# The second prompt tile's attention moved from ahead of the output projection to behind the first tile's expert dots

### Which function is being tuned?

```python
def nsa_attend(q, ...):            # 8 query heads, 2 key/value heads of 128
    o_cmp = softmax(q . compressed keys) @ compressed values
    o_sel = softmax(q . picked keys) @ picked values
    o_win = softmax(q . window keys) @ window values
    return gate0 * o_cmp + gate1 * o_sel + gate2 * o_win
def compress_blocks(kv, cmp_pe, cmp_w1, cmp_b1, cmp_w2):   # also over all cached pages of the samples
    hid = gelu(einsum('bnlshd,slde->bnshe', blocks + pe, cmp_w1) + b1)
    return einsum('bnshe,sed->bnshd', hid, cmp_w2)
def one_block(hb):                 # experts, for 128 tokens
    eid, gate = top 16 of each of 8 heads
    act = gelu(einsum('nd,nhkd->nhk', hb, u_tab[eid]))
    return einsum('nhk,nhkd->nd', gate * act, v_tab[eid])
x = x + g1 * (mixed @ w_out)
x = x + g2 * peer_ffn(h)
```

### What was edited?

The eight turns of tile 1 leave the loop ahead of the output projection, which now waits for the eight turns of tile 0 alone. They are done after the experts of tile 0 are chosen: TensorE does them ahead of the cached pages, VectorE puts two dots into each turn. Rows of values that they need are copied by GpSimd to a place that stays; the eight gating operations of the delta part become two wider ones, and a third of the tiles of `peer_wq` lies elsewhere and is loaded by two DMAs each. Eight cached pages are asked for ahead of w1. w1 is loaded in three stages: 16 of its 64 blocks at once, 15 once VectorE has done four dots, 33 once the last turn of tile 1 is over. Gathers from number 24 on wait until all of w1 is in.

```diff
@@ dve_kv: attention of tile 0 alone
-            for i in range(N_ATT):
+            for i in range(HEADS):
+                dve_att_scale(dve, i)
 ...
-                if i + 2 < N_ATT:
-                    tops(i + 2)
-                if i >= HEADS:
-                    dve_o_gate(dve, i - HEADS)
+                if i + 2 < HEADS:
+                    dve_att_tops(dve, i + 2)
+                if i == 4:
+                    dve.wait_ge(sem("o_normed"), HEADS)
+                    dve.wait_ge(sem("z_ready"), 1)
+                    dve_o_gate(dve, 0, P)
+                if i == 0:
+                    dve.wait_ge(sem("state_out"), 16)
                 if i >= 1:
-                    move(i - 1)
-            move(N_ATT - 1)
+                    dve_att_move(dve, i - 1)
+            dve_att_move(dve, HEADS - 1)
@@ pe_out
-            pe.wait_ge(sem("o_moved"), N_ATT)
-            pe.wait_ge(sem("delta_mixed"), HEADS)
+            pe.wait_ge(sem("o_moved"), HEADS)
+            pe.wait_ge(sem("delta_mixed"), 1)
@@ new, called first in pe_window
+        def pe_late_att(pe):
+            pe.wait_ge(sem("keyscores"), HEADS)
+            pe.wait_ge(sem("rows_out"), 8)
+            pe.wait_ge(sem("rows_kept"), 4)
+            pe_att_scores(pe, HEADS)
+            pe_att_scores(pe, HEADS + 1)
+            pe_ids(pe, 0)
+            pe.wait_ge(sem("ids_ready"), 1)
+            for i in range(HEADS, N_ATT):
+                if i + 2 < N_ATT:
+                    pe_att_scores(pe, i + 2)
+                pe_att_turn(pe, i)
+                if i > HEADS:
+                    pe_att_out(pe, i - 1)
+            pe_att_out(pe, N_ATT - 1)
@@ dve_window
+            dve_att_tops(dve, HEADS)
+            dve_att_tops(dve, HEADS + 1)
             dve_ids(dve, 0)
             dve_dots(dve, 0, 0, 4)
             dve_gates(dve, 0)
             dve.sem_inc(sem("work_clear"), 1)
-            dve_dots(dve, 0, 4, SLOTS)
+            for i in range(HEADS, N_ATT):
+                n = 4 + 2 * (i - HEADS)
+                dve_att_scale(dve, i)
+                if i + 2 < N_ATT:
+                    dve_att_tops(dve, i + 2)
+                dve_dots(dve, 0, n, n + 1)
+                if i > HEADS:
+                    dve_att_move(dve, i - 1)
+                dve_dots(dve, 0, n + 1, n + 2)
+            dve_att_move(dve, N_ATT - 1)
+            dve_dots(dve, 0, 20, SLOTS)
@@ sp_cmp
-            for n in range(4):
+            for n in range(8):
                 load_cmp(sp, n)
-            for n_, (to, s, l0, l1) in enumerate(w1_parts):
-                if n_ == len(w1_parts) - 1:
+            sp.dma_start(w2.rearrange("p (s d) -> p s d", s=2), io["cmp_w2"][0].rearrange("s e d -> e s d")).then_inc(sem("w1_back"), 16)
+            for to, s, l0, l1, stage in w1_parts:
+                if stage == 1:
                     sp.wait_ge(sem("work_clear"), 1)
+                if stage == 2:
+                    sp.wait_ge(sem("o_mm_att"), N_ATT)
                 sp.dma_start(to, io["cmp_w1"][0, s, l0:l1].rearrange("l d e -> d l e")).then_inc(sem("w1_back"), 16)
@@ pe_cmp, ahead of the pages
+            pe.wait_ge(sem("score_read"), N_ATT)
+            pe.wait_ge(sem("pt_moved"), N_ATT)
@@ pool_gather
+                if e == 24:
+                    pool.wait_ge(sem("w1_back"), 16 * (len(w1_parts) + 1))
```

More of the change, by code:

```diff
@@ L937, in old @@
             return r
-        w2b, hpart, hidp, ckTp, cvp, cmpk = old(256), old(256), old(32), old(16), old(256), old(2 * CMP * 17)
+        w2b, hpart, hidp, ckTp, cvp, cmpk = old(256), old(256), old(32), pT[:, 4752:4768], pT[:, 4768:5024], old(2 * CMP * 17)
         egb, krows, vrow = old(64), [old(P), old(P)], old(P)
@@ L996, in dve_o_norm, with dve_o_gate @@
                 dve.tensor_tensor(mix3[:, 8 + h, :], mix3[:, 8 + h, :], bank(4 + h % 4)[:, 0:TC], ALU.mult).then_inc(sem("o_normed"), 1)
[L998 to L1001, removed]
+        def dve_o_gate(dve, lo, hi):
+            dve.scalar_tensor_tensor(mix3[:, 8:16, lo:hi], mix3[:, 8:16, lo:hi], gnT, pT3[:, B_Z:NBLK, lo:hi], ALU.mult, ALU.mult
+                                     ).then_inc(sem("delta_mixed"), 1)
         def pe_step(pe):
@@ L1105, in layer_program @@
         cvp3 = cvp.rearrange("p (h d) -> p h d", h=KVH)[0:NCP]
-        score = [work[:, 4608:5128], work[:, 5128:5648], levels[:, 0:520]]
+        scores_at = [[work[:, 4608:5128], work[:, 5128:5648], levels[:, 0:520]],
+                     [work[:, 4608:5128], work[:, 5128:5648], work[:, 2048:2568]]]
+        score_of = lambda i: scores_at[i // HEADS][i % 3]
+        kept_rows = pT[:, 2112:3136].rearrange("p (t c d) -> p t c d", t=NT, d=HD)
+        dist_kept = pT[:, 3696:3952]
         PT = [v3(work, 5648 + 640 * i, 5, P) for i in range(2)]
         stat = [[cols(f"{n}{i}", 3) for i in range(3)] for n in ("top", "total")]
-        dist3, cdist3, cseen3 = v3(dist, 0, NT, T), v3(cdist, 0, NT, NCP), v3(cseen, 0, NT, NCP)
+        dist_of = [dist[:, 0:T], dist_kept]
+        cdist3, cseen3 = v3(cdist, 0, NT, NCP), v3(cseen, 0, NT, NCP)
+        value_rows = lambda t, kt, br, kh: kvr[:, kt, (6 if br == 0 else 10) + kh, :] if t == 0 else kept_rows[:, kt, 2 * br + kh, :]
         G_W1 = G_NEXT
@@ L1116, in full_at, with pool_distances @@
             eng.wait_ge(full[G % RING], full_base[G % RING] + 16 * (G // RING + 1))
+        def pool_distances(pool, c, t):
+            step(pool, c, pool.iota(dist_of[t], [[-1, T]], base=t * P, channel_multiplier=1, allow_small_or_imprecise_dtypes=True))
+            step(pool, c, pool.affine_select(out=dist_of[t], in_=dist_of[t], compare_op=ALU.is_ge, fill=FAR, base=t * P,
+                                             pattern=[[-1, T]], channel_multiplier=1))
         def pool_att_consts(pool):
             c = sem("att_consts")
+            pool_distances(pool, c, 0)
             for t in range(NT):
-                step(pool, c, pool.iota(dist3[:, t, :], [[-1, T]], base=t * P, channel_multiplier=1, allow_small_or_imprecise_dtypes=True))
-                step(pool, c, pool.affine_select(out=dist3[:, t, :], in_=dist3[:, t, :], compare_op=ALU.is_ge, fill=FAR, base=t * P,
-                                                 pattern=[[-1, T]], channel_multiplier=1))
                 step(pool, c, pool.iota(cdist3[:, t, :], [[-CMP, NCP]], base=t * P - (CMP - 1), channel_multiplier=1,
@@ L1142, in pool_att @@
                 pool.dma_start(to.rearrange("b s h d -> b (s h d)"), kvs.rearrange("p c d -> p (c d)")[:, 512 * i:512 * i + 512]).then_inc(sem("kv_out"), 16)
+            pool.wait_ge(sem("cmpk_ready"), 3)
+            for kt in range(NT):
+                for br in range(2):
+                    mark(sem("rows_kept"), pool.tensor_copy(kept_rows[:, kt, 2 * br:2 * br + 2, :], kvr[:, kt, 6 + 4 * br:8 + 4 * br, :]))
+            pool_distances(pool, sem("rows_kept"), 1)
         out_sems.update(win_copied=16 * NB, kv_out=96)
@@ L1198, in pe_kv @@
             pe.wait_ge(sem("q_scaled_att"), 1)
[L1200 to L1225, removed]
+            pe_att_scores(pe, 0)
+            pe_att_scores(pe, 1)
             pe_o_spread(pe, range(4, HEADS))
@@ L1228, in pe_kv @@
             pe.wait_ge(sem("o_normed"), HEADS)
-            for i in range(N_ATT):
-                t = i // HEADS
-                if i + 2 < N_ATT:
-                    scores(i + 2)
-                s = score[i % 3]
-                pe.wait_ge(sem("p_ready"), i + 1)
-                if i >= 1:
[L1236 to L1241, removed]
+            for i in range(HEADS):
+                if i + 2 < HEADS:
+                    pe_att_scores(pe, i + 2)
+                pe_att_turn(pe, i)
+                if i >= 1:
+                    pe_att_out(pe, i - 1)
@@ L1242, in pe_kv, with pe_att_scores @@
                 if i + 2 < 8:
                     pe_outer(pe, i + 2)
-            outputs(N_ATT - 1)
+            pe_att_out(pe, HEADS - 1)
+        def pe_att_scores(pe, i):
+            t, h = divmod(i, HEADS)
+            kh, nk = h // 4, P * (t + 1)
+            q = pT3[:, h, col(t)]
+            if i >= 2:
+                pe.wait_ge(sem("score_read"), i - 1)
+            pe.matmul(bank(i % 2)[:, 0:nk], q, pT3[:, B_SK + kh, 0:nk], start=True, stop=True)
+            pe.matmul(bank(i % 2)[:, nk:2 * nk], q, pT3[:, B_WK + kh, 0:nk], start=True, stop=True)
+            pe.matmul(cmp_scores(i), q, ckTp[:, kh * NCP:(kh + 1) * NCP], start=True, stop=True).then_inc(sem("score_mm"), 1)
@@ new lines, in pe_att_turn, with pe_att_out @@
+        def pe_att_turn(pe, i):
+            t, s = i // HEADS, score_of(i)
+            pe.wait_ge(sem("p_ready"), i + 1)
+            if i >= 1:
+                pe.wait_ge(sem("pt_moved"), i)
+            for k in range(2 * (t + 1)):
+                pe.transpose(bank(4 + i % 2)[:, k * P:(k + 1) * P], s[:, k * P:(k + 1) * P], ident[:])
+            pe.transpose(bank(6)[0:NCP, 0:P], s[:, 512:520], ident[:]).then_inc(sem("pt_T"), 1)
+        def pe_att_out(pe, i):
+            t, h = divmod(i, HEADS)
```

(129 more changed lines are left out.)

### Where does the old version spend its time?

One profiled execution on the slowest core, in us unless ns is written; L12 is line 12 of the kernel. 1 busy time (PEld: TensorE's weight loads), 2 busy tenths in 40 slices (PEclk: granted clock), 3 DMA queues, 4 the chain that ended last, 5 costly groups with the idle time before them and its releaser, 6 DMA issues.

```text
span 2625.9 us, 31456 instructions
## 1 busy us (share of the span) xinstructions
PE 1837.9 (70%) x11629; PEld 1208.7 (46%) x11629; DVE 1092.6 (42%) x1948; ACT 417.1 (16%) x944; POOL 705.5 (27%) x600
## 2 busy tenths in 40 slices
PE   5899999988889953676739898674343306565574
PEld 2577777868868952565735565221111202211120
DVE  2200002515674497766670007316877870000014
ACT  0100000122272221435310110201100100000021
POOL 1000000000010024434363223345643662232234
PEclk9999999999999975877869999767656556777686
DMA  9999997444037689999999999999999999999998
GB/s 384 346 327 326 347 326 235 128 110 147 11 110 238 204 285 415 413 412 412 413 419 413 419 415 418 411 406 382 394 393 391 404 390 388 341 422 421 421 419 361
DMA packets 285414, 894.06 MB, mean 340 GB/s; under 512 B 26407, under 2 KB 160603, under 8 KB 212115
## 3 DMA queue, kind: packets, MB, share of 16 engines
q0 software_dynamic: 78384, 569.78, 53.5%
q1 hardware_dynamic: 178962, 296.36, 32.1%
q10 hardware_dynamic: 27916, 25.95, 3.0%
HBM read 883.35 MB, written 17.21 MB: 343 GB/s over the span
## 4 chain that ended last, share of the span: by engine, by line
DMA 40%; PE 34%; DVE 11%; POOL 6%; issue 4%; SPq 3%; ACT 1%; DVEq 0%; POOLq 0%; PEldq 0%; ACTq 0%
DMA sb_ring<-in_peer_u_dram,sb_dist 18%; DMA sb_ring<-in_peer_v_dram,sb_modT 18%; PE ps L426 14%; POOL sb_ring L2741 6%; DVE sb_ring L2186 4%; PE ps L2657 4%; PE ps L213 3%; PE ps L1938 2%; SPq L1429 2%; DMA sb_ring<-in_w_ada_dram 2%; SPq L1428 1%; PE ps L2369 1%; PE ps L777 1%; PE ps L787 1%; PE ps L2406 1%
## 5 line engine op out<-in xcount | busy, mean ns | idle before, releaser
L2186 DVE SCALAR_TENSOR_TENSOR sb_ring<-sb_ring,sb_pT 128x2048 f32<-128x2048 f32 x264 | 603.1, 2292 | 233.5 <-DMA sb_ring<-in_peer_u_dram,sb_dist 189.7
L2741 POOL DMA_INDIRECT sb_ring<-in_peer_u_dram,sb_dist x256 | 393.2, 1536 | 540.5 <-DVE sb_ring L2186 369.8
L2657 PE MATMUL ps<-sb_ring,sb_xT 128*32 128x512 f32 x2048 | 337.2, 757 | 183.5 <-DMA sb_ring<-in_peer_v_dram,sb_modT 181.2
L2741 POOL DMA_INDIRECT sb_ring<-in_peer_v_dram,sb_modT x256 | 253.0, 988 | 553.7 <-PE ps L2657 528.2
L426 PE MATMUL ps<-sb_hT,sb_ring 128*128 128x264 f32 x1600 | 360.3, 387 | 0.0
L426 PEld LDWEIGHTS ps<-sb_hT,sb_ring 128*128 128x128 f32 x1600 | 302.7, 190 | 63.6 <-issue 12.6
L2657 PEld LDWEIGHTS ps<-sb_ring,sb_xT 128*32 128x32 f32 x2048 | 51.1, 121 | 406.8 <-DMA sb_ring<-in_peer_v_dram,sb_modT 351.2
L2485 PE MATMUL ps<-sb_ident,sb_ring 128*128 128x128 f32 x512 | 105.7, 365 | 135.7 <-DMA sb_ring<-in_cache_cmp_kv_dram 110.3
L2485 PEld LDWEIGHTS ps<-sb_ident,sb_ring 128*128 128x128 f32 x512 | 79.6, 187 | 159.6 <-DMA sb_ring<-in_cache_cmp_kv_dram 128.7
L1735 PE MATMUL ps<-sb_work,sb_pT 128*64 128x512 f32 (+1 forms) x96 | 68.2, 803 | 109.2 <-ACT sb_work L1613 107.2
L2539 ACT ACTIVATE sb_pT<-ps 128x256 f32<-128x256 f32 x256 | 127.4, 659 | 99.9 <-PE ps L2485 99.7
(11 more groups left out here) (613 smaller groups left out, 2390.2 us busy)
## 6 DMA issues: line engine op xcount, KB each, us to landing
sb_ring<-in_w_ada_dram SPq DMA_DIRECT2D x48, 2048.0 KB, 10.3
sb_ring<-in_w_in_dram SPq DMA_DIRECT2D x26, 2048.0 KB, 14.3
sb_ring<-in_peer_wq_dram SPq DMA_DIRECT2D x18, 1024.0 KB, 14.6
sb_ring<-in_cache_cmp_kv_dram SPq DMA_DIRECT2D x68, 256.0 KB, 12.5
sb_ring<-in_w_out_dram SPq DMA_DIRECT2D x8, 2048.0 KB, 8.8
sb_ring<-in_cache_cmp_kv_dram ACTq DMA_DIRECT2D x60, 256.0 KB, 10.6
sb_ring<-in_w_out_dram SPq DMA_DIRECT2D x14, 1024.0 KB, 9.5
sb_pT<-in_peer_wq_dram SPq DMA_DIRECT2D x14, 1024.0 KB, 17.0
```

The lines of the kernel that those rows point to most:

```text
L2186: dve.scalar_tensor_tensor(R3(rows), R3(rows), 1.0, h2r[t] if t < NT else R3(h2w), ALU.mult, ALU.mult, accum_out=(dots if t < NT else dots ...
L2657: mm = pe.matmul(bank(G % 2)[32 * q:32 * q + 32, :], w, rows[:, 512 * q:512 * q + 512], start=j == 0, stop=j == last)
L2741: pool.indirect_dma_start(rbuf[e % NBUF], None, io["peer_u" if kind == "u" else "peer_v"][0], bass.IndirectOffsetOnAxis(index, 0)).then_in ...
```

### How long did it take before?

| what | value |
| --- | --- |
| median of three runs | 2627.58 us (2624.62 to 2632.6) |
| span of the profiled execution | 2625.9 us |
| busy: TensorE, VectorE, ScalarE, GpSimd | 70%, 42%, 16%, 27% of the span |
| chain of waits, largest shares | DMA 40%, TensorE 34%, VectorE 11%, GpSimd 6% |
| HBM over the span | 343 GB/s |
| slices of 65.6 us in which the DMA engines are below 90% busy | 8 of 40, all in the first 15 |

### Faster or slower?

Change in run time: +0.68%.

The changed kernel took 2644.98 us by the median (2642.32 to 2651.28), the kernel before 2630.09 us in the same comparison. The ratio is 1.0068 with a 95% interval of 1.0048 to 1.0088: 0.7% slower, some 18 us by the ratio (the two medians are 14.9 us apart). The profiled executions have spans of 2640.6 and 2625.9 us, 14.7 us apart.

The account below looks back on a forecast made before the run. VectorE was taken to bound the stretch ahead of the output projection and the first dots, DMA the rest. Terms summed as 28 - 25 - 5 + 10, about 8 us gained: 2619 us, range 2601 to 2635.

Parts of the forecast that it names:

- tile 1's turns ahead of the projection: Ahead of the output projection, without tile 1's operations on VectorE, everything up to the choice of experts comes 31 us earlier.
- w_out waiting behind the store of the samples' states: At the output projection, w_out's third and fourth parts wait for the states to leave; 3 us allowed, leaving 28 us.
- a late w_out: Slower case: w_out 8 us late, gathers held beyond the last turn: 2637 us; slower was given 0.18.
- lost DMA time on the first 20 dots: In the first 20 dots, eight turns keep VectorE the limit: about 79 us for 22 MB DMA could carry in 54; 25 lost.
- the late half of w1 and the restart of the gathers: After the first 20 dots, half of w1 is exposed and gathers restart from empty buffers: another 5 us or so lost.
- pages and half of w1: Some 4 MB come in behind VectorE's work and no longer press on the DMA-bound rest: 10 us gained.
- 28 - 25 - 5: Forecast's sum without its 10 us credit: 28 us gained up to the choice of experts, 25 and 5 lost in the dots.
- the rest, from the first token on: The DMA-bound remainder to the kernel's end: order and bytes as before.

### Why it became slower where a small gain was forecast

When the second half of the first tile's expert layer starts (its first product is called the first token here), the traces of both kernels have moved 395.8 MB, and from 1050 us on both move 411 to 415 GB/s in most stretches. So the account up to there is one of bytes. GB/s by stretches of 25 us, from the two traces:

| stretch from, us | 725 | 750 | 775 | 800 | 825 | 850 | 875 | 900 | 925 | 950 | 975 | 1000 | 1025 |
| --- | --- | --- | --- | --- | --- | --- | --- | --- | --- | --- | --- | --- | --- |
| before | 171 | 65 | 169 | 174 | 288 | 301 | 89 | 252 | 271 | 288 | 387 | 418 | 411 |
| after | 225 | 10 | 188 | 352 | 345 | 116 | 247 | 275 | 215 | 231 | 296 | 273 | 363 |

At 950 us the changed kernel is 4.8 MB ahead (sum of differences 193 GB/s, times 25 us): the choice of experts is done 21.4 us earlier. From 950 to 1025 it moves 20.0 MB where the kernel before moves 27.3, and from 1025 to 1050 another 1.2 MB less. At 1050 us it is 3.7 MB behind, and 3.7 MB at 413 GB/s are 9.0 us. The first token comes 9.0 us later. **The main cause is that the eight turns stand among the first 20 dots: from the choice of experts to dot 20 the changed kernel needs 74.8 us, the kernel before 51.7. DMA is partly idle there, because VectorE, which does both turns and dots, frees the gather buffers more slowly, and because the rest of w1, and the cached pages behind it, are asked for only after the last turn. The earlier start did not pay for it; a third of it was lost in the output projection, in the main to a wait for w_out.**

With the turns left out (tile 1 then has no attention) the kernel moved 37.6 MB from 950 to 1050 us, as the kernel before does, and its first token was 11.8 us earlier: what a lead of 4.8 MB is worth (11.6 us at 413 GB/s). Its time was 0.997 of the kernel before, against 1.0068 with the turns. When gathers do not wait for w1 from number 24 on, the turns cost too: 1.0042 with them and 0.9973 without, some 18 us. How much of this is VectorE's pace and how much the late loads stays open, as leaving out the turns changes both. Of the 7.3 MB that the changed kernel moves less from 950 to 1025 us, 7.0 are loads and 0.3 gathers, but its dots, which free the buffers for gathers, also started 17.6 us earlier.

Point by point:

- The forecast said that tile 1's turns ahead of the projection are worth 31 us. The projection did start 33.2 us earlier. Right.
- It allowed 3 us for w_out waiting behind the store of the samples' states. The projection took 70.3 us instead of 59.2, 11.1 us longer: 6.45 us of waiting for w_out, and 4.6 us of slower products, in two stretches whose mean granted clock is 0.87 and 0.85 of full speed, between TensorE's two levels of 1.2 and 2.4 GHz, where the kernel before has the upper one throughout (1.00). Ahead of the first of these stretches TensorE was busy for 9.96 of 13.8 us, ahead of the second it stood still. With the store cut to a thirty-second in the changed kernel the projection took 61.2 us, the time was 1.0020 of the kernel before instead of 1.0068, and the first token came 6.2 us earlier; the same cut in the kernel before changed nothing that the times could show (1.0009). This term was mis-sized, by 3 to 8 us. The forecast named a late w_out among the ways to a slower kernel, with 8 us.
- It put 25 us of lost DMA time on the first 20 dots with the turns among them: 79 us in which DMA could have brought their 22 MB in 54. By dots the turns gave back 23.1 us (21.4 ahead at the choice of experts, 1.7 behind at dot 20). That VectorE sets the pace there was right. The size is right in part by luck, as both its parts were too large: dot 0 to dot 20 took 70.3 us and brought 19.9 MB.
- It gave 5 us to the late half of w1 and the restart of the gathers. Dot 23 was 0.8 us ahead, dot 24 6.4 us behind: 7.2 us by dots. Without the wait of the gathers for w1 the first token came 6.8 us earlier and the ratio was 1.0042 instead of 1.0068, with overlapping intervals. Nearly right.
- It credited 10 us for pages and half of w1, some 4 MB, that come in behind VectorE's work and no longer press on DMA later. This step failed: the loads did not come in there, and what had come in was no lead over the kernel before. From 950 to 1025 us the loads of w1 and pages brought 1.1 MB, in the kernel before 8.1. By dot 24 (1041.1 us, and 1034.7 in the kernel before) the queues of the plain loads had moved 208.95 MB since the start, in the kernel before 209.42: it too brings w1 and pages beside its first gathers. From dot 24 (6.4 us late) to the last dot (9.1 us late) nothing was won back. Without this credit the forecast's own sum is 28 - 25 - 5, 2 us slower, and with w_out's 11 us it is 10 us slower, beside 9.0 measured at the first token.
- The forecast took the rest, from the first token on, as unchanged. In the profiled executions it is 1250.0 us instead of 1244.3. It is 1246.0 us for the kernel before with the store cut, and for the changed kernel 1247.9 with the store cut, 1249.6 without the gathers' wait for w1, 1246.8 without the turns, and 1251.2 without both. Whether these 5.7 us are scatter or belong to the change stays open; no run isolated them. The 18 us by the ratio have an interval of 13 to 23 us, of which the account above explains 9.0.

The gathers' wait for w1 is not the main cause, and it isn't simply wasted either. Without the turns it made no difference (0.9970 with it, 0.9973 without): the dots then finished 14.4 us earlier, but w1 and the pages came later, and TensorE's work on the pages ended last.

### What carries over to other kernels?

Work moved off the front of a stage is won only if what then starts earlier isn't held up by something else, and if the place where it lands has room on the engine that feeds DMA. Where six buffers are freed by VectorE's dots, VectorE sets the pace of the gathers, even in a kernel that is limited by DMA on the whole: look at the GB/s of the stretch itself, not at the average. DMA time that is free there is of use only if other loads have been asked for by then; here they waited for the same turns. Keep the account in bytes, ahead and behind at one point of time: it adds up across engines, and it shows whether bytes that come in early are a lead over the kernel before at all.

### What did the runs show of the hardware?

Loads beside gathers were slower than their size suggests. DMA issues from 940 to 1060 us (out<-in, queue, KB, us to landing): first the kernel after, where no new gathers were asked for from 1017.5 to 1035.5, then the changed kernel with neither the late turns nor the gathers' wait for w1, and for this one the two queues from 980 to 1025 (packets, MB, share of the engines' time).

```profile
sb_pT<-in_cmp_w_dram SPq DMA_DIRECT2D x1, 512.0 KB, 4.5
```

```profile
sb_pT<-in_cmp_w_dram SPq DMA_DIRECT2D x1, 512.0 KB, 46.2
q0 software_dynamic: 2332, 17.01, 90.7%
q1 hardware_dynamic: 2312, 1.67, 11.5%
```

A part of w1 of 512 KB landed after 4.5 us while no new gathers were asked for, and after 46.2 us beside gathers (part of which it stood behind other loads of its own queue). From 980 to 1025 us gathers and loads were both under way throughout: the gathers moved 17.01 MB in 2332 packets and the loads 1.67 MB in 2312. In the kernel before, from 1000 to 1030, it is 11.09 MB in 1529 packets and 1.45 MB in 1465. By the Trainium skill, "DMA: Bandwidth & Descriptors", section "Queues, rings and completion order", each DMA engine goes round the queues that have work and drains one whole packet from each. The trace agrees as far as the nearly equal numbers of packets show; with equal numbers the queue with the larger packets, here the gathers with some 7.3 KB against 0.7, gets the larger share of the bytes.
